# First round's setup between the last two projection tiles, a late activation, and a moved normalisation, in a one-core delta-rule kernel

**Trace summary.** How to read it: one execution, slowest core, us unless ns; L and a number is a source line. 1 busy time by engine, 2 the same in 40 slices (tenths; PEclk the granted TensorE clock), 3 DMA queues, 4 the chain that set the end, 5 groups by cost and what they waited for, 6 DMA issues and landing times.

```text
span 1682.4 us, 33697 instructions
## 1 busy us (share of the span) xinstructions
PE 1618.1 (96%) x11631; PEld 1506.8 (90%) x11639; DVE 1144.0 (68%) x2334; ACT 918.4 (55%) x1712; POOL 497.8 (30%) x414
## 2 busy tenths in 40 slices
PE   7999999999999989999999999999999999999998
PEld 6899899999898879988999999999999888888886
DVE  4787766665656565487549999988888655555554
ACT  2665444444455555564535444588989645454544
POOL 3000245555300004000017777775656200000000
PEclk9999999999999999999999999999999999999999
DMA  9668210118454325435635555554444555555553
GB/s 294 208 181 276 74 51 30 47 51 267 126 158 126 113 90 160 133 100 165 145 92 167 171 165 173 163 161 132 145 129 136 168 194 191 196 189 196 190 196 127
DMA packets 211817, 255.67 MB, mean 152 GB/s; under 512 B 15911, under 2 KB 193803, under 8 KB 211723
## 3 DMA queue, kind: packets, MB, share of 16 engines
q1 hardware_dynamic: 211723, 254.39, 49.4%
HBM read 253.29 MB, written 1.05 MB: 151 GB/s over the span
## 4 chain that ended last, share of the span: by engine, by line
PE 74%; DVE 10%; DMA 6%; issue 3%; ACT 3%; SPq 2%; POOL 1%; DVEq 0%; ACTq 0%
PE ps L2164 21%; PE ps L2735 21%; PE ps L2717 9%; DMA raw<-in_u_experts 4%; PE ps L2705 3%; PE ps L2335 2%; PE ps L2184 2%; DVE raw L1935 2%; PE ps L2433 2%; SPq L574 2%; PE ps L2347 2%; PE ps L2348 2%; PE ps L2510 1%; DVE w_lo L1349 1%; DMA arena<-in_ada_w 1%
## 5 line engine op out<-in xcount | busy, mean ns | idle before, releaser
L733 POOL TENSOR_TENSOR w_lo<-raw,w_hi 128x1024 fp32r<-128x1024 f32 x128 | 307.7, 2408 | 333.4 <-ACT w_hi L1227 333.4
L2164 PE MATMUL ps<-x_hi,w_hi 128*128 128x256 f32 x1088 | 314.2, 289 | 8.2 <-DVE w_lo L1349 3.0
L2164 PE MATMUL ps<-x_lo,w_hi 128*128 128x256 f32 x1088 | 309.0, 284 | 0.0
L2164 PE MATMUL ps<-x_hi,w_lo 128*128 128x256 f32 x1088 | 308.9, 284 | 0.0
L2123 DVE TENSOR_TENSOR w_lo<-raw,w_hi 128x1024 fp32r<-128x1024 f32 x124 | 152.0, 1226 | 143.4 <-ACT w_hi L1327 143.4
L1327 ACT ACTIVATE w_hi<-raw 128x1024 fp32r<-128x1024 f32 x124 | 131.6, 1061 | 168.0 <-PE ps L2735 168.0
L2164 PEld LDWEIGHTS ps<-x_hi,w_hi 128*128 128x128 f32 x1088 | 209.7, 193 | 13.7 <-issue 4.9
L2164 PEld LDWEIGHTS ps<-x_lo,w_hi 128*128 128x128 f32 x1088 | 210.0, 193 | 0.3 <-issue 0.2
L2164 PEld LDWEIGHTS ps<-x_hi,w_lo 128*128 128x128 f32 x1088 | 209.8, 193 | 0.0
L1227 ACT ACTIVATE w_hi<-raw 128x1024 fp32r<-128x1024 f32 x128 | 134.9, 1054 | 118.1 <-DVE raw L1935 118.0
L2680 PE MATMUL ps<-x_hi,w_hi 128*128 128x256 f32 x576 | 166.3, 289 | 9.4 <-ACT arena L1249 8.9
(11 more groups left out here) (423 smaller groups left out, 3806.9 us busy)
## 6 DMA issues: line engine op xcount, KB each, us to landing
raw<-in_u_experts SPq DMA_DIRECT2D x512, 128.0 KB, 2.6
raw<-in_v_experts SPq DMA_DIRECT2D x128, 512.0 KB, 3.4
arena<-in_ada_w SPq DMA_DIRECT2D x22, 1024.0 KB, 8.0
raw<-in_a_w_in SPq DMA_DIRECT2D x12, 1024.0 KB, 5.8
arena<-in_a_w_in SPq DMA_DIRECT2D x12, 1024.0 KB, 5.6
raw<-in_b_w_in SPq DMA_DIRECT2D x8, 1024.0 KB, 5.5
arena<-in_b_w_in SPq DMA_DIRECT2D x8, 1024.0 KB, 5.4
raw<-in_w_in SPq DMA_DIRECT2D x8, 1024.0 KB, 5.5
```

Source lines behind the costliest of these rows:

```text
L733: pool.tensor_tensor(UTL[e], UT[e % 2], UTH[e].bitcast(F32), ALU.subtract).then_inc(utl_ready, 1)
L2164: ins = mm(o[:, b * S:b * S + S], w[:, slot, kk, b * P:b * P + P], xx[:, (kk + turn) % KC, :], start=(kk == 0 and n == 0), stop=(kk == k - ...
```

**Old kernel.**

| what | value |
|---|---|
| time, median of three runs | 1687.78 us (1682.67 to 1689.05) |
| the profiled execution: its time, its span | 1684.26 us, 1682.4 us |
| granted TensorE clock, mean of the span | 0.996 |
| TensorE matmuls (PE), busy | 1618.1 us, 96% |
| VectorE (DVE), busy | 1144.0 us, 68% |
| ScalarE (ACT), busy | 918.4 us, 55% |
| GpSimd (POOL), busy | 497.8 us, 30% |
| share of the chain that ended last | PE 74%, DVE 10%, DMA 6%, issue 3%, ACT 3% |

**Computes.**

```python
def gdn_mixer(h, w_in, conv_w, A_log, dt_bias, norm_w, w_out):
    proj = h @ w_in                                  # 1024 -> 4096 + 2048 + 32
    qkv, z, b, a = jnp.split(proj, ...)
    qkv = jax.nn.silu(causal_depthwise_conv(qkv, conv_w))
    q, k, v = jnp.split(qkv, ...)                    # 8 q/k heads, 16 v heads, of 128
    q = l2norm(q) * GDN_HEAD_DIM ** -0.5
    k = l2norm(k)
    beta = jax.nn.sigmoid(b)
    g = -jnp.exp(A_log) * jax.nn.softplus(a + dt_bias)
    o = gated_delta_rule(q, k, v, g, beta)           # a triangular solve per chunk and head
    zg = jax.nn.silu(z)
    return (rmsnorm(o, norm_w) * zg) @ w_out
```

**Patch.** Four things change. The two norm sums and the two gate sums go on TensorE between tiles 21 and 22, and tile 23 is cut into halves, with the first round's key products before the first half and its row products before the second. ScalarE evicts the last two z tiles with a plain copy, and a SiLU over the four blocks of both runs in the last round, with the activation table loaded before and after it. In every round the second head's normalisation (`normed(..., 1)`) goes from before `close_level(i, 0)` to behind `mask_level(i, 1)`. The memsets of the mask buffers go behind the first round's `starts`, but for 512 columns that go before `lowers`; the nine clock-keeping matmuls of the setup go away. The transposes of the first round's `setup_x0` write banks 2 and 3, and the high part of output tile 1 is made inside the last round.

```diff
@@ -215,7 +215,7 @@
         def wo_block(k):
             return WO_BANKS[k // 2][:, (k % 2) * S:(k % 2) * S + S]
 
-        scs_ready, vl_ready, gate_acc = sem("scs_ready"), sem("vl_ready"), sem("gate_acc")
+        scs_ready, vl_ready, gate_acc, z_late = sem("scs_ready"), sem("vl_ready"), sem("gate_acc"), sem("z_late")
         E0 = 72
 
         def group_at(n, m, late):
@@ -363,6 +363,7 @@
         LT.append([at(31744 + 256 * g_, 256) for g_ in range(2)])
         BV.append([at(32256 + 256 * g_, 256) for g_ in range(2)])
         A2 = [ps[0][:, 0:256], ps[1][:, 0:256]]
+        A2_FIRST = [ps[2][:, 0:256], ps[3][:, 0:256]]
         B2 = [ps[0][:, 256:512], ps[1][:, 256:512]]
         ROWS = [ps[6], ps[7]]
         DIAG = two(at(26880, 256))
@@ -880,23 +881,30 @@
                 act.wait_ge(g_ln, r.at + 1)
                 act.activation(r.rn, r.rn, ACT.Exp, scale=-0.5).then_inc(g_rn, 1)
 
-            for u in range(8):
-                if u < 7:
-                    hi(T_AIN + 16, 0, u + 2)
-                else:
+            def z_tile(u, func=ACT.Silu):
+                product(T_AIN + 16, 0, u)
+                act.activation(ZB[:, 2 * u:2 * u + 2, :], bank(T_AIN, u)[:, :], func).then_inc(bank_free, 1)
+
+            def late_silu():
+                act.wait_ge(bank_free, 2 + T_AOUT - N_ADA)
+                act.activation(ZB[:, 12:16, :], ZB[:, 12:16, :], ACT.Silu).then_inc(z_late, 1)
+                exp_and_ln()
+
+            for u in range(6):
+                hi(T_AIN + 16, 0, u + 2)
+                z_tile(u)
+                if u == 4:
                     act.wait_ge(cv_out, 16)
-                    for r in range(2):
-                        squares(Round(r))
-                product(T_AIN + 16, 0, u)
-                act.activation(ZB[:, 2 * u:2 * u + 2, :], bank(T_AIN, u)[:, :], ACT.Silu).then_inc(bank_free, 1)
+                    act.wait_ge(gate_acc, KC)
+                    squares(Round(0))
+                    squares(Round(1))
 
             exp_and_ln()
             act.wait_ge(tail_dve, 15)
             act.activation(EGT, NGT[:, 1, :], ACT.Exp, scale=-1.0).then_inc(tail_act, 1)
-
-
-            for r in range(2):
-                norms(Round(r))
+            norms(Round(0))
+            act.wait_ge(gate_acc, 2 * KC)
+            norms(Round(1))
 
             def setup_keys(r):
                 act.wait_ge(g_k0, r.count(1, 1))
@@ -933,7 +941,7 @@
             def setup_x0(r):
                 for g in range(2):
                     act.wait_ge(h_xT, r.nth(g))
-                    act.activation(XX[r.side][g][:, 0:256], A2[g], ACT.Copy).then_inc(h_x0, 1)
+                    act.activation(XX[r.side][g][:, 0:256], (A2 if r.at else A2_FIRST)[g], ACT.Copy).then_inc(h_x0, 1)
 
             def finish_first(r):
                 for g in range(2):
@@ -966,6 +974,8 @@
             def inner(i, f, n):
                 if f:
                     finish_first(f)
+                if n is None:
+                    late_silu()
                 if n:
                     setup_keys(n)
                     setup_rows(n)
@@ -979,6 +989,8 @@
                     finish_out(f)
                 if n:
                     setup_v(n)
+                else:
+                    hi(T_AOUT, 0, 1)
                 if f:
                     finish_norms(f)
                 if n:
@@ -989,14 +1001,16 @@
                     act.wait_ge(h_out, 2 + GQ)
                     split_x(1, ZB[:, 0:8, :], 24)
 
+            hi(T_AIN + 16, 0, 8)
             setup_keys(Round(0))
+            z_tile(6, ACT.Copy)
             setup_rows(Round(0))
             setup_decays(Round(0))
+            z_tile(7, ACT.Copy)
             setup_v(Round(0))
             setup_x0(Round(0))
             act.wait_ge(raw_free, 8 + N_ADA)
             rounds(inner)
-            hi(T_AOUT, 0, 1)
             finish_first(Round(GQ - 1))
             finish_second(Round(GQ - 1))
             finish_out(Round(GQ - 1))
@@ -1542,13 +1556,11 @@
                         v.wait_ge(gate_acc, KC * u + kk)
                         v.scalar_tensor_tensor(GSUM[:, u, :, :], w, col, GSUM[:, u, :, :], ALU.mult, ALU.add).then_inc(gate_acc, 1)
 
-            for u in range(7):
+            for u in range(6):
                 lo(T_AIN + 16, 0, u + 2)
                 if 1 <= u < 5:
                     first_gate((u - 1) // 2, (u - 1) % 2)
 
-            v.wait_ge(lo_ready, tile_no(T_AOUT, 0, 0))
-            v.memset(zeroed, 0.0)
             v.wait_ge(tail_tr, 1)
             v.tensor_scalar(pshare[:, 0:32], ps[3][:, 0:32], -1.0, None, ALU.mult).then_inc(tail_dve, 1)
             v.tensor_copy(pshare[:, 32:64], ps[3][:, 32:64]).then_inc(tail_dve, 1)
@@ -1623,6 +1635,8 @@
                                            BV[r.side][g][:, 128:256], ALU.mult, ALU.add).then_inc(h_og, 1)
 
             def normed(r, g):
+                if r.at >= 6:
+                    v.wait_ge(z_late, 1)
                 v.wait_ge(h_orn, r.nth(g))
                 v.wait_ge(h_os, r.nth(g))
                 v.scalar_tensor_tensor(OS[g], OS[g], COLS[:, CAN:CAN + 1], RNo[g], ALU.mult, ALU.mult).then_inc(h_og, 1)
@@ -1638,10 +1652,10 @@
                 mask_level(i, 0)
                 if f and n:
                     normalised(n)
+                close_level(i, 0)
+                mask_level(i, 1)
                 if f and f.at:
                     normed(Round(f.at - 1), 1)
-                close_level(i, 0)
-                mask_level(i, 1)
                 if n:
                     keys(n)
                 close_level(i, 1)
@@ -1668,19 +1682,23 @@
                 close_level(i, 5)
 
             v.sem_inc(h_out, 2)
+            v.wait_ge(bias_in, 32)
+            v.wait_ge(raw_free, 8 + N_ADA)
+            gates(0, (ps[4], ps[5]))
             normalised(Round(0))
             normalised(Round(1))
             keys(Round(0))
+            lo(T_AIN + 16, 0, 8)
+            decays(Round(0))
+            betas(Round(0))
+            v.wait_ge(lo_ready, tile_no(T_AOUT, 0, 0))
+            v.memset(zeroed[:, 0:512], 0.0)
+            lowers(Round(0))
+            starts(Round(0))
+            v.memset(zeroed[:, 512:2048], 0.0)
             v.wait_ge(g_norm, 4)
             for b_ in GBh:
                 v.memset(b_, 0.0)
-            v.wait_ge(bias_in, 32)
-            v.wait_ge(raw_free, 8 + N_ADA)
-            gates(0, (ps[4], ps[5]))
-            decays(Round(0))
-            betas(Round(0))
-            lowers(Round(0))
-            starts(Round(0))
             rounds(inner)
             lo(T_AOUT, 0, 1)
             normed(Round(GQ - 2), 1)
@@ -2244,15 +2262,16 @@
             ins.then_inc(tail_T, 1)
             for u in range(1, 4):
                 columns_tile(T_AIN, 0, u)
-            with pe.Fori(0, 5) as i:
+            with pe.Fori(0, 4) as i:
                 for u in range(4, 8):
                     columns_tile(T_AIN, i, u)
             pe.wait_ge(tail_act, 1)
-            pe.wait_ge(tail_dve, 5)
+            pe.wait_ge(tail_dve, 13)
             for j in range(4):
                 ins = pe.transpose(ps[3][:, 16 * j:16 * j + 16], BG[0:16, j * 128:j * 128 + 128], ident[0:16, 0:16])
             ins.then_inc(tail_tr, 1)
-            pe.wait_ge(bank_free, 2 + T_AOUT - N_ADA)
+            for u in range(20, 22):
+                columns_tile(T_AIN, 0, u)
             def gate_rows(w, bank, u):
                 for kk in range(KC):
                     ins = mm(bank[:, (u % 2) * TW:(u % 2) * TW + TW], CONDR[:, kk, :], w[:, kk, :],
@@ -2270,8 +2289,7 @@
             for u in range(2):
                 pe.wait_ge(gate_acc, KC * (u + 1))
                 mm(ps[4 + u].rearrange("p (t n) -> p t n", t=2), ones, GSUM[:, u, :, :], start=True, stop=True).then_inc(raw_free, 2)
-            pe.wait_ge(tail_dve, 15)
-            pe.wait_ge(tail_nbe, 1)
+            columns_tile(T_AIN, 0, 22)
             A_, B_ = [ps[2], ps[4]], [ps[3], ps[5]]
 
             def setup_rows(r):
@@ -2312,7 +2330,7 @@
                         pe.wait_ge(h_orn, f.nth(g))
                     pe.wait_ge(h_xt, r.nth(g))
                     for cc in range(2):
-                        ins = pe.transpose(A2[g][:, cc * 128:cc * 128 + 128], XX[r.side][g][:, 256 + cc * 128:384 + cc * 128], ident)
+                        ins = pe.transpose((A2 if r.at else A2_FIRST)[g][:, cc * 128:cc * 128 + 128], XX[r.side][g][:, 256 + cc * 128:384 + cc * 128], ident)
                     ins.then_inc(h_xT, 1)
 
             def modulator(r, n):
@@ -2417,12 +2435,16 @@
                 level_d(i, 5)
 
             setup_keys(Round(0))
+            columns_half(T_AIN, 0, 23, 0)
+            pe.wait_ge(tail_dve, 15)
+            pe.wait_ge(tail_nbe, 1)
             setup_rows(Round(0))
+            columns_half(T_AIN, 0, 23, 1)
             pe.wait_ge(cv_out, 16)
             setup_values(Round(0))
-            keep_clock(ps[2][:, 0:P], 9)
             setup_x0(Round(0), None)
             pe.wait_ge(gate_ready, 2)
```

(1 more changed line is left out.)

**Estimate beforehand.** The prediction took the kernel around the change to be bound by a chain that stops TensorE. Savings of 4.4 us in the setup and 4.5 in the rounds gave 1687.8 - 8.8 = 1679.0 us, range 1672 to 1687.

**Effect.** Faster: a run takes 0.68% less time than it did.

The changed kernel takes 1674.58 us (median of 4 runs, 1673.16 to 1675.71) against 1686.22 us for the kernel before (4 runs, 1682.67 to 1689.05). The ratio is 0.9932 with a 95% interval of 0.9913 to 0.9952, that is 11.6 us less, 8.1 to 14.7 by the interval.

What follows compares the result with a forecast made beforehand.

Steps and rivals of the forecast that it cites:

- the uncovered setup of the first round: Between last projection tile and first level, 14.25 us with nothing beside it; 9.9 would stay exposed, about 4.4 us saved.
- the four sums: In the first round's setup, four 512-column sums still need TensorE and stay exposed: 4 times 0.86 = 3.4 us.
- the key and row products: In the first round's setup, these products on TensorE stay exposed for about 1.5 us.
- value transposes and the tail from the starts to the first level: In the setup, transposes about 0.5 us exposed, then 3.3 us of tail that cannot begin before tile 23's second half.
- the memsets that had come to stand before the first mask: After the setup's starts, five memset pieces of 0.48 us per 512 columns, of which 1.2 us counted on the path.
- TensorE's own level products fill part of the freed time: In rounds 2 to 6, normalisation of 0.77 and 0.72 us leaves the path, but only 0.9 us a round is counted.
- The last round, for which nothing was counted: Moving the second head's normalisation behind the next mask was counted to save nothing in the last round.
- The late activation: On ScalarE, two table loads at 1.28 us and about 1 us of last-round work fit idle time; counted zero.
- the rounds' term: Moving the second head's normalisation saves 0.9 us in each of rounds 2 to 6, 4.5 us in all.
- The price on the other side: If both the setup's waits stay and the late activation delays the last round by 3.6 us, time ends near 1691 us.

**Why the prediction was right.**

**The main cause.** The kernel became 11.6 us faster because two stalls of TensorE in the first block were shortened: its wait in rounds 2 to 6 for a subtraction that stood behind the second head's normalisation on VectorE (5.6 us in the trace; the kernel before with that move alone took 1680.12 us, 6.0 us less), and the uncovered setup of the first round (4.4 us in the trace; the changed kernel without that move took 1681.22 us, 4.9 us less than the kernel before).

**The setup.** Of the 14.25 us between the last projection tile and the first level the prediction left 9.9 exposed, a gain of 4.4. The stretch around it, from ScalarE's high part of tile 23 to VectorE's first mask, fell from 26.4 to 22.0 us, the same 4.4. The terms of the forecast held: the four sums, which only changed their place, took 3.44 us (3.4 was said); the key and row products about 1.3 (1.5); value transposes and the tail from the starts to the first level together 3.65 (3.8); the memsets that had come to stand before the first mask held TensorE for 1.2 us (1.2). They come to 9.6 us, which would leave 4.7; that forecast and stretch agree to the tenth is luck, as the same setup took 26.2 us in another execution, where TensorE kept its full clock. That the gain needs the covering, and that the new order on VectorE alone does not give it, was shown by running tile 23 whole ahead of the key products: the stretch went back to 26.3 us and the kernel took 1680.12 us. About 0.5 us of that loss, by an estimate from the rows, comes from the low part of a weight tile that stood in VectorE's way there.

**The rounds.** The prediction counted 0.9 us in each of five rounds, 4.5 in all. The place and the rounds were right, the size was somewhat low: a round fell from 23.9 to 22.8 us, 1.1 each and 5.6 in all. The step that was mis-sized is "TensorE's own level products fill part of the freed time": of the 1.49 us of normalisation that left the path they filled, by subtraction, 0.4 and not 0.6. TensorE then works without a gap by its modelled ends, busy for 100.00 of the 100 us from 250 to 350 against 95.43, so no more can be had there from VectorE's order. The last round, for which nothing was counted, stayed at 21.5 us.

**The late activation.** The SiLU of the last two z tiles, moved into the last round, was counted at zero, and it costs nothing there: the last round kept its 21.5 us. On ScalarE in the last round the two loads and the SiLU (L890) fit in the idle time before the second copy of the round (L957):

```profile
360.33 1.28 ACT L890 ACT_TABLE_LOAD   x1
361.63 1.06 ACT L890 ACTIVATE arena<-arena 128x1024 f32<-128x1024 f32 x1
362.70 1.28 ACT L744 ACT_TABLE_LOAD   x1
364.49 0.50 ACT L957 ACTIVATE arena<-ps 128x128 f32<-128x128 f32 x2 [0.50 <-PE ps L2388]
```

It ends half a microsecond before the copy is due, so there was little more room. With the SiLU put back at the eviction, four table loads came into the setup, and VectorE's last step of the first round came 3.3 us later in the trace, 1.8 of them behind the first mask, where the granted clock was low too; but that kernel took 1675.57 us, which cannot be told apart from 1674.58. The page "ScalarE: Activation LUTs" of the Trainium skill (What ACT_TABLE_LOAD costs) gives 1283 ns for a load, which agrees with the 1.28 us here. The same section adds a drain of about 1380 ns to each switch; the changed kernel's trace does not show one, the SiLU starts 0.02 us after its load.

**The sum.** The prediction was 8.8 us off a median of 1687.8, that is 1679.0 us; the trace shows 10.1 us from the high part of tile 23 to the output projection, the times 11.6 with an interval of 8.1 to 14.7. Of the 1.3 us between prediction and trace, 1.1 are the rounds' term. The 1.5 us between trace and times lie inside the interval, and the profiled executions differ by amounts of this size in stretches that the change leaves alone: before tile 23 the changed kernel is 2.0 us earlier (the kernel before with only the normalisation moved, 1.6), and in the attention it loses 3.2 us. The price on the other side, near 1691 us if the setup's waits stay and the last round is held up by 3.6 us, was summed wrongly: neither condition touches the 4.5 us of the rounds, and with them it is 1686.9.

**What to carry to other kernels.**

Look at what an in-order engine does between two steps of another engine's chain: 1.5 us of work that nobody waited for yet stood before a subtraction that the matmuls waited for, and moving it by two steps gave 5.6 us over five rounds. To hide a chain of short dependent steps, cut the independent work into pieces and lay one on each wait; the same tile as one piece left nothing of the 4.4 us, most of it for want of cover. Work on the bounding engine that is only moved (3.4 us of sums here) still counts in full.

**What the runs showed of the hardware.**

**The clock of TensorE.** At the end of the forgetting attention TensorE has little to do for some microseconds, 1.26 us in one stretch of 4. In the kernel before it kept its clock there; in the changed kernel it fell to 0.50, the lower of its two levels (1.2 of 2.4 GHz), for the same work. Before, then after, with the stretches shifted by the 12 us between the traces:

```profile
592.00:596.00 4.00, 1.26 (x10) 1.05 (x10) 3.15 (x7) 0.00 (x0) 0.00 (x0) 1.00 0.00 0
596.00:600.00 4.00, 2.32 (x16) 1.60 (x14) 2.98 (x12) 2.50 (x10) 0.00 (x0) 1.00 0.00 0
```

```profile
580.00:584.00 4.00, 1.26 (x5) 1.08 (x5) 3.08 (x6) 0.00 (x0) 0.00 (x0) 0.76 0.00 0
584.00:588.00 4.00, 3.05 (x12) 1.91 (x11) 1.86 (x7) 1.73 (x8) 0.00 (x0) 0.50 0.00 0
```

From the attention's first output product to the third block's key products it took 133.8 us before and 137.0 after; in the four variants of these kernels it took 133.7, 134.7, 135.6 and 137.0. So the same stretch of little work costs from nothing to 3 us. The page "TensorE: Matmul & The Clock Gate" of the Trainium skill (What's actually happening) says that a gate sets the array's clock by how busy the engine has been; the fall after little work agrees, that it is missing in some traces does not follow from the busy time shown here. Whether the change itself makes it likelier was not settled. In the setup, too, the clock fell in some traces: with tile 23 run whole, where TensorE waited longer, it was 0.75 and 0.83 in the two 12 us windows from 192, in the changed kernel 1.00. The clock-keeping matmuls of the kernel before did not decide it: with them the kernel before stood at 0.66 from 200 to 204 us and the same setup, with only the normalisation moved, at 1.00; without them the changed kernel stood at 1.00.

**VectorE beside GpSimd.** The same normalisation instruction took 0.83 us in the round before the last of the kernel before, while GpSimd was at work (eight elementwise instructions from 345.45, 5.34 us), and 0.48 us at 364.18 in the same trace, where GpSimd had been idle since 361.60:

```profile
347.59 0.83 DVE L1628 SCALAR_TENSOR_TENSOR arena<-arena,small 128x256 f32<-128x256 f32 x1
```

```profile
364.18 0.48 DVE L1628 SCALAR_TENSOR_TENSOR arena<-arena,small 128x256 f32<-128x256 f32 x1
```

The page "SBUF — State Buffer" of the Trainium skill (Who interferes with whom) says that a VectorE instruction with two inputs in SBUF contends with a GpSimd instruction that reads there; the pair of rows agrees, though no run here took GpSimd's work away.
